# A two-layer attention and expert trunk: how unused blocks are skipped, when the expert rows are gathered, and on which engine the adaLN products are summed

## The chip, the cores and the metric

One core of a Trainium2 chip runs the kernel. The metric is the device time of one launch in microseconds (us). The kernel before takes 1823.37 us, the median of 3 runs (1820.4 to 1825.62).

## What is computed

The input is x, 512 tokens of 1024 features in float32, and a condition vector c of 1024. Cut to what matters:

```python
cond = silu(c)
for l in range(2):
    mod = cond @ w_ada[l] + b_ada[l]                  # 1024 x 6144: shifts, scales, gates
    sh_m, sc_m, g_m, sh_f, sc_f, g_f = split(mod, 6)
    h = rms_norm(x, g1[l]) * (1 + sc_m) + sh_m
    x = x + g_m * token_mixers(h)                     # four attention branches A, B, C, D, each gated
    h = rms_norm(x, g2[l]) * (1 + sc_f) + sh_f
    x = x + g_f * moe_ffn(h)                          # shared expert + top 2 of 16 experts
```

The products `cond @ w_ada[l]` are called the adaLN products here. The branches are forgetting attention (A), stick-breaking attention (B), latent attention (C) and band attention with a relative bias (D), each with 4 heads over 512 keys. `moe_ffn` sends every token to 2 of 16 experts of width 256 and adds the two results, weighted.

## The kernel before, in words

The program is written per engine, with semaphores between the engines by hand. Names: PE is TensorE, DVE is VectorE, ACT is ScalarE, POOL is GpSimd, SP is SyncE, which issues the loads of weights.

**Pieces.** `piece_list` sets the one order in which weights are loaded and used. A piece is up to 128x2048 numbers (1 MB) and goes into one of the raw slots. ACT rounds it to a high part (`w_hi`, L926), POOL or DVE makes the low part (`w_lo` = raw - high; POOL L1858 whole, L1862 in four quarters of 128x512; DVE L1690), and PE multiplies three times per tile (L454 to L456). `slot_of` and `before` say which slot a piece takes and whose end SP waits for.

**adaLN products.** The vector `mod` is needed in 48 columns of 128 per layer. The first 16 columns of layer 0 come ahead of everything, as 8 pieces of 1 MB (`ada_first`, `ada_first_sums`): pieces 0, 3 and 7 go through PE (`ADA_BY_PE`, L484), pieces 1, 4 and 6 are multiplied by POOL (`ADA_BY_POOL`, L1880), 2 and 5 by DVE (L1287), and DVE sums the 8 products of each of these five (L1289). PE adds over the partitions (L491). The other 80 columns (`ada_half` pieces of 512 KB, rows of 128 numbers) are spread over the 8 attention branches by `ada_during`, 12 in each branch of layer 0 and 8 in each of layer 1. For each, POOL multiplies (L1850, two instructions), DVE sums over the 8 chunks (`ada_sum`, L1310), PE adds over the partitions (`ada_later`, L500, in the bank `tr`) and DVE adds the bias (L1303).

**Attention.** `attend` runs 16 units (4 heads by 4 blocks of 128 queries), with the steps of three units interleaved: PE makes the scores of unit i, transposes the probabilities of unit i-2 into `tr` (L617), multiplies a part of the gates (`gate_part`, 12 matmuls), and weighs the values of unit i-2 (L625), for which it needs DVE's copy `probT` (L1511). DVE ends a unit with `ada_sum`.

**Experts.** Tokens are scattered to `x_rows` in blocks of 128 rows: one block for each of the 16 experts, and up to 7 overflow blocks (`EXTRA`) where an expert has more than 128 tokens; their number is in `used`, read from `blk_i`. Block j: PE transposes its rows, multiplies gate and up (`hidden`), transposes the product, multiplies down (`down`), DVE scales by the gate row (L1761) and ACT stores the block to `y_rows` (L1202). `from_block` is nested: its level j holds the gate and up work of block j and the down work of block j-1. `if_used` wraps the overflow work of each engine in a branch; the other side (L149 to L154) adds to every semaphore what the skipped work would have added:

```python
    with engine.Else():
        if compute:
            engine.drain().then_inc(*signals[0])
            signals = signals[1:]
        for sem, by in signals:
            engine.sem_inc(sem, by)
```

At the end POOL waits for the stores of blocks 21 and 22 (which, where they are not used, is the sum that these branches make) and issues eight gathers by row number (L1934), two for each of four tiles of tokens, into `gate` and `merged`; DVE adds each to x (L1771, L1774) and, in layer 0, norms the tiles for the next layer (`norm_tile`); at the end of layer 1 SP stores x. SP's first load of the next layer waits for `gathered1_2`.

## Time and profile before

| | before |
|---|---|
| median of 3 runs | 1823.37 us (1820.4 to 1825.62) |
| the profiled execution, its own time | 1824.03 us |
| its span from the first to the last instruction | 1822.2 us |
| mean granted TensorE clock | 0.951 |
| PE busy | 1601.8 us (88%) |
| DVE busy | 1051.0 us (58%) |
| ACT busy | 741.3 us (41%) |
| POOL busy | 846.5 us (46%) |
| DMA | 314.25 MB, mean 172 GB/s |

The span lies 1.8 us below the execution's own time. Busy means that an instruction of the engine ran; PE's overlapping weight loads are a track of their own (PEld). A wait is the idle time of an engine before an instruction, put down to what ended it.

### The profile page before, as it was taken

The page shows a single profiled execution, that of the slowest core. Times are in us where ns is not written, and L with a number is a line of the kernel's source. Part 1 is how long each engine was busy: PE and PEld are TensorE (multiplying, and loading weights), DVE is VectorE, ACT ScalarE, POOL GpSimd, SP SyncE. Part 2 cuts the span into 40 slices and gives each one's busy share as a digit, 9 for nine tenths or more (in the row PEclk, how much of TensorE's full clock was granted, in tenths as well). Part 3 has the DMA queues.
Part 4 walks back from the last instruction along what each step waited for, and adds up shares of the span by engine and source line. Part 5 has one row for each costly group of instructions (what it writes and reads, how often), then busy time and mean ns, then how long its engine had stood idle before and what let it go on. Part 6 is the DMA issues. An engine that isn't in the chain of part 4 may idle for free.

```text
span 1822.2 us, 23336 instructions
## 1 busy us (share of the span) xinstructions
PE 1601.8 (88%) x8880; PEld 1349.4 (74%) x8880; DVE 1051.0 (58%) x1794; ACT 741.3 (41%) x1035; POOL 846.5 (46%) x599
## 2 busy tenths in 40 slices
PE   5799998899999989999649999978999998899992
PEld 5687786678777768888538878766877776888881
DVE  5426548646666464777551444755465465477774
ACT  1323245433332242767333334553342224267660
POOL 2354455455575534444244435425547354434441
PEclk9999999999999998999879999889999999999996
DMA  8244354245554237899453233222332322889994
GB/s 290 70 137 146 125 150 151 84 139 177 171 157 143 69 114 267 313 382 379 167 182 93 84 117 90 85 72 87 118 120 92 116 70 72 292 289 382 382 361 163
DMA packets 249212, 314.25 MB, mean 172 GB/s; under 512 B 8448, under 2 KB 196480, under 8 KB 249088
## 3 DMA queue, kind: packets, MB, share of 16 engines
q1 hardware_dynamic: 231568, 255.38, 42.7%
q10 hardware_dynamic: 12368, 38.35, 5.5%
q0 software_dynamic: 5152, 18.88, 2.9%
q8 instruction: 76, 1.25, 0.3%
q14 instruction: 48, 0.39, 0.1%
HBM read 268.54 MB, written 44.04 MB: 172 GB/s over the span
## 4 chain that ended last, share of the span: by engine, by line
PE 53%; DVE 22%; POOL 7%; DMA 7%; ACT 6%; issue 5%; ACTq 1%; SPq 1%; DVEq 0%; POOLq 0%
PE pj L454 13%; PE pj L456 13%; PE pj L455 13%; PE ov L625 4%; DVE hT_lo L1690 4%; ACT hT_hi L926 3%; POOL w_lo L1862 2%; DMA raw<-in_w_in 2%; PE tr L617 2%; DVE val L1761 2%; POOL merged L1891 2%; DVE hT_lo L1714 2%; PE sc L609 2%; ACT w_hi L926 1%; DVE w_lo L1690 1%
## 5 line engine op out<-in xcount | busy, mean ns | idle before, releaser
L454 PE MATMUL pj<-w_hi,hT_hi 128*128 128x256 f32 (+3 forms) x1744 | 615.7, 353 | 23.9 <-POOL w_lo L1858 11.9
L1862 POOL TENSOR_TENSOR w_lo<-raw,w_hi 128x512 fp32r<-128x512 f32 (+2 forms) x304 | 391.5, 1321 | 468.4 <-ACT w_hi L926 468.4
L456 PE MATMUL pj<-w_hi,hT_lo 128*128 128x256 f32 (+3 forms) x1744 | 594.5, 341 | 0.0
L455 PE MATMUL pj<-w_lo,hT_hi 128*128 128x256 f32 (+3 forms) x1744 | 594.4, 341 | 0.0
L454 PEld LDWEIGHTS pj<-w_hi,hT_hi 128*128 128x128 f32 x1744 | 335.5, 192 | 80.9 <-POOL w_lo L1858 16.2
L456 PEld LDWEIGHTS pj<-w_hi,hT_lo 128*128 128x128 f32 x1744 | 333.9, 191 | 36.9
L455 PEld LDWEIGHTS pj<-w_lo,hT_hi 128*128 128x128 f32 x1744 | 334.9, 192 | 32.0 <-issue 0.5
L926 ACT ACTIVATE w_hi<-raw 128x2048 fp32r<-128x2048 f32 (+2 forms) x94 | 178.3, 1897 | 200.7 <-PE pj L456 136.1
L1850 POOL TENSOR_TENSOR raw<-raw,cond 128x512 f32<-128x512 f32 x160 | 168.0, 1074 | 108.3 <-DMA raw<-in_w_ada 108.3
L1310 DVE TENSOR_REDUCE ada_part<-raw 128x128 f32<-128x1024 f32 x80 | 158.8, 1986 | 3.8 <-POOL raw L1850 3.8
L1069 ACT ACTIVATE logit<-logit,mneg 128x128 f32<-128x128 f32 (+1 forms) x96 | 54.0, 563 | 217.7 <-DVE mneg L1494 217.6
L625 PE MATMUL ov<-val,probT 128*128 128x64 f32 x640 | 97.8, 285 | 29.1 <-DVE probT L1511 21.0
L625 PEld LDWEIGHTS ov<-val,probT 128*128 128x128 f32 x640 | 86.9, 198 | 38.3 <-DVE probT L1511 27.5
L1858 POOL TENSOR_TENSOR w_lo<-gate,w_hi 128x2048 fp32r<-128x2048 f32 x11 | 52.6, 4783 | 76.4 <-ACT w_hi L926 76.4
L1525 DVE TENSOR_SCALAR qn<-ov,rinv 128x64 f32<-128x64 f32 x96 | 27.2, 284 | 96.0 <-PE ov L625 94.5
L1891 POOL TENSOR_TENSOR merged<-merged,gate 128x512 f32<-128x512 f32 x48 | 59.9, 1284 | 36.7 <-DVE gate L1551 36.7
L454 PE MATMUL pj<-w_hi,oT_hi 128*128 128x512 f32 x160 | 70.0, 438 | 2.5 <-DVE proj L1725 2.5
L455 PE MATMUL pj<-w_lo,oT_hi 128*128 128x512 f32 x160 | 67.7, 423 | 0.0
L456 PE MATMUL pj<-w_hi,oT_lo 128*128 128x512 f32 x160 | 67.5, 422 | 0.0
L1858 POOL TENSOR_TENSOR w_lo<-raw,w_hi 128x2048 fp32r<-128x2048 f32 x9 | 43.4, 4819 | 51.1 <-ACT w_hi L926 51.1
L454 PE MATMUL pj<-hT_hi,oT_hi 128*128 128x512 f32 x136 | 55.6, 409 | 11.0 <-DVEq L151 5.7
L617 PE MATMUL tr<-const,logit 128*128 128x128 f32 x320 | 61.6, 291 | 1.2 <-ACT logit L1076 1.2
(322 smaller groups left out, 2590.8 us busy)
## 6 DMA issues: line engine op xcount, KB each, us to landing
raw<-in_w_in SPq DMA_DIRECT2D x48, 1024.0 KB, 6.2
raw<-in_w_ada SPq DMA_DIRECT2D x80, 512.0 KB, 4.0
y_rows<-val ACTq DMA_DIRECT2D x34, 512.0 KB, 6.9
x_rows<-mask SPq DMA_DIRECT2D x23, 512.0 KB, 7.9
raw<-in_e_up SPq DMA_DIRECT2D x11, 1024.0 KB, 13.8
gate<-in_e_up SPq DMA_DIRECT2D x11, 1024.0 KB, 14.3
gate<-in_e_gate SPq DMA_DIRECT2D x10, 1024.0 KB, 13.7
merged<-in_e_down SPq DMA_DIRECT2D x10, 1024.0 KB, 12.3
```

The source lines that it names most:

```text
L454: nc.tensor.matmul(dst, sta[0], mov[0], start=first, stop=False)
L455: nc.tensor.matmul(dst, sta[0], mov[1], start=False, stop=False)
L456: return nc.tensor.matmul(dst, sta[1], mov[0], start=False, stop=final)
L617: mm = nc.tensor.transpose(dst[:, s * P:(s + 1) * P], logit[u % 3][:, s * P:(s + 1) * P], ident)
L625: mm = nc.tensor.matmul(dst[:, 0:HD], probT[:, s * P:(s + 1) * P], val[b % 2][:, s, h * HD:(h + 1) * HD], start=s == 0, stop=s == t)
L926: nc.scalar.activation(whi(p), raws(p), ACT.Copy).then_inc(*ev("w_high", p))
L1310: nc.vector.tensor_reduce(ada_part[:], rawp(q).rearrange("p (k n) -> p n k", k=KC), AX.X, ALU.add).then_inc(*ev("ada_summed", q))
L1690: nc.vector.tensor_tensor(wlo(q), raws(q), whi(q).bitcast(F32), ALU.subtract).then_inc(*ev("w_low_by_dve", q))
L1850: ins = nc.gpsimd.tensor_tensor(w[:, k:k + 4], w[:, k:k + 4], cond[:, k:k + 4].unsqueeze(2).to_broadcast([P, 4, P]), ALU.mult)
L1858: ins = nc.gpsimd.tensor_tensor(wlo(p), raws(p), whi(p).bitcast(F32), ALU.subtract)
L1862: ins = nc.gpsimd.tensor_tensor(wlo(p)[:, i:i + n], raws(p)[:, i:i + n], whi(p)[:, i:i + n].bitcast(F32), ALU.subtract)
L1891: nc.gpsimd.tensor_tensor(m, m, g, ALU.add).then_inc(*ev("merged_ready", (l, b, t, n)))
```

## The change

It has four parts.

1. **Skipping.** An unused block is skipped in silence: no semaphore is added to. The overflow work of a layer counts on semaphores of its own (`scoped`), waits stand inside the branches, and each engine signals once that it has left the experts (`experts_left_by_pe`, `_dve`, `_act`, `_pool`). Several semaphores are merged under new names (`act_setup`, `dve_setup`, `high_made`). SP's overflow loads are nested like the blocks (`overflow`).
2. **Down pieces.** ACT rounds the down piece of block j at the end of level j, ahead of the store of block j-1, instead of at the start of level j+1.
3. **Gathers.** For each token the lower and the higher of its two row numbers are told apart (`order`, 12 small DVE instructions per layer, ahead of the expert blocks). The four gathers of the lower rows are issued when all blocks but the last are stored, into `early` (parts of `qT`, `qn` and the logit tiles, now one tensor `work`), and added to x first; the four of the higher rows follow the store of the last block.
4. **adaLN.** A piece holds fewer rows of w_ada and 512 columns (2 KB in a row). DVE multiplies and sums in one pass per chunk (`weigh`: a `tensor_scalar` for a fresh sum, `scalar_tensor_tensor` otherwise), four instructions for each of the first 8 pieces that it has (PE has 0, 3 and 6), two for each `ada_half` piece. POOL does none of it. PE and the bias addition come once in four pieces, with four columns.

The low parts in quarters on POOL stand in the kernel before as they do after (L1862).

```diff
-ADA_BY_PE, ADA_BY_POOL = (0, 3, 7), (1, 4, 6)
+ADA_BY_PE = (0, 3, 6)
...
-def if_used(cnt, engine, used, j, compute=True):
+def if_used(cnt, engine, used, l, j, otherwise=None):
...
-    first = len(cnt.signals)
+    outer, cnt.scope = cnt.scope, f"_over{l}"
     with engine.If(used > j - N_EXP):
         yield
-    totals = {}
-    for sem, by in cnt.signals[first:]:
-        totals[sem.num] = sem, by + totals.get(sem.num, (sem, 0))[1]
-    signals = list(totals.values())
-    with engine.Else():
-        if compute:
-            engine.drain().then_inc(*signals[0])
-            signals = signals[1:]
-        for sem, by in signals:
-            engine.sem_inc(sem, by)
+    if otherwise:
+        with engine.Else():
+            otherwise()
+    cnt.scope = outer
...
             def ada_later(l, n):
 
+                if n % 4 < 3:
+                    return
                 q = q_of["ada_half", l, n]
                 pe.wait_ge(*af("ada_summed", q))
                 dst = open_bank("tr", ("mod", l, n))
-                nc.tensor.matmul(dst[:, 0:1], ada_part[:], ones[:, 0:1], start=True, stop=True).then_inc(
-                    *ev("tr_full", ("mod", l, n)))
+                for j in range(4):
+                    mm = nc.tensor.matmul(dst[:, j:j + 1], ada_part[:, j * P:(j + 1) * P], ones[:, 0:1], start=True, stop=True)
+                mm.then_inc(*ev("tr_full", ("mod", l, n)))
...
                 from_block(0)
+                pe.drain().then_inc(*ev("experts_left_by_pe", l))
+                pe.wait_ge(*af("experts_left_by_act", l))
+                pe.wait_ge(*af("experts_left_by_dve", l))
+                last.clear()
...
-                            high_until(q_of["down_e", l, j - 1])
                             act.wait_ge(*af("tr_full", ("aT_e", l, j - 1)))
...
                         if j + 1 < BLOCKS:
                             high_until(q_of["up_e", l, j + 1])
+                        if j < BLOCKS:
+                            high_until(q_of["down_e", l, j])
                         if j >= 1:
                             y = y_blk[(j - 1) % 2]
...
+            def weigh(acc, w, k0, fresh, name):
+
+                for k in range(w.shape[1]):
+                    c = cond[:, k0 + k:k0 + k + 1]
+                    if fresh and k == 0:
+                        ins = nc.vector.tensor_scalar(acc, w[:, k, :], c, None, ALU.mult)
+                    else:
+                        ins = nc.vector.scalar_tensor_tensor(out=acc, in0=w[:, k, :], scalar=c, in1=acc, op0=ALU.mult, op1=ALU.add)
+                    sig = ev(*name) if k == w.shape[1] - 1 else ev("dve_step", (*name, k))
+                    ins.then_inc(*sig)
+                    dve.wait_ge(*(af(*name) if k == w.shape[1] - 1 else af("dve_step", (*name, k))))
...
             def ada_sum(l, n):
 
                 q = q_of["ada_half", l, n]
-                dve.wait_ge(*af("ada_weighed", q))
-                nc.vector.tensor_reduce(ada_part[:], rawp(q).rearrange("p (k n) -> p n k", k=KC), AX.X, ALU.add).then_inc(
-                    *ev("ada_summed", q))
+                dve.wait_ge(*af(f"raw{slot_of[q]}_loaded", q))
+                weigh(ada_part[:], rawp(q).rearrange("p (k n) -> p k n", k=2), n % 4 * 2, n % 4 == 0, ("ada_summed", q))
...
                 for t in range(NT):
                     xs = x[:, t, :]
-                    dve.wait_ge(*af(f"gathered0_{t}", l))
-                    step(nc.vector.scalar_tensor_tensor(out=xs, in0=gate[:, t, :], scalar=w_tok[:, 0, t:t + 1], in1=xs,
-                                                        op0=ALU.mult, op1=ALU.add), ("mix", l, t))
+                    dve.wait_ge(*af("gathered0", l))
+                    nc.vector.scalar_tensor_tensor(out=xs, in0=early[t], scalar=w_ord[:, 0, t:t + 1], in1=xs,
+                                                   op0=ALU.mult, op1=ALU.add).then_inc(*ev("dve_step", ("mixed", l, t)))
...
+                def end_of(blocks):
+
+                    for j in (blocks - 3, blocks - 2):
+                        pool.wait_ge(*af(f"y_stored{j % 2}", (l, j)))
+                    for t in range(NT):
+                        pool.indirect_dma_start(early[t], None, y_rows,
+                                                bass.IndirectOffsetOnAxis(ap=rows_o[:, 0, t:t + 1], axis=0)).then_inc(*gathered[t])
+                    j = blocks - 1
+                    pool.wait_ge(*af(f"y_stored{j % 2}", (l, j)))
+
                 def from_block(j):
 
-                    pool.wait_ge(*af("w_high", q_of["up_e", l, j]))
-                    with if_used(cnt, pool, used, j):
+                    with if_used(cnt, pool, used, l, j, otherwise=lambda: end_of(j)):
                         low_until(q_of["up_e", l, j])
                         if j + 1 < BLOCKS:
                             from_block(j + 1)
+                        else:
+                            end_of(BLOCKS)
...
-                for t in range(NT):
-                    for i in range(2):
-                        pool.indirect_dma_start((gate, merged)[i][:, t, :], None, y_rows,
-                                                bass.IndirectOffsetOnAxis(ap=rows_i[:, i, t:t + 1], axis=0)).then_inc(
-                            *ev(f"gathered{i}_{t}", l, 16))
+                for t in range(NT):
+                    pool.indirect_dma_start(gate[:, t, :], None, y_rows,
+                                            bass.IndirectOffsetOnAxis(ap=rows_o[:, 1, t:t + 1], axis=0)).then_inc(
+                        *ev(f"gathered1_{t}", l, 16))
```

Three places show how the instructions move. The first is DVE in branch A of layer 0, at two successive units: the copy of the transposed probabilities (`probT`, which is a part of `work` now), the end of the unit, and what stands between it and the next unit's scores. Before:

```order
L1511 COPY probT<-tr 128x256
L1303 TENSOR_TENSOR mod<-tr,cols 128x1
L1523 RECIPROCAL rinv<-rowsum 128x1
L1525 TENSOR_SCALAR qn<-ov,rinv 128x64
L1310 TENSOR_REDUCE ada_part<-raw 128x128
L1491 ISA logit,mmax<-sc,mask 128x128
```

And now:

```order
L1557 COPY work<-tr 128x256
L1569 RECIPROCAL rinv<-rowsum 128x1
L1571 TENSOR_SCALAR qn<-ov,rinv 128x64
L1320 SCALAR_TENSOR_TENSOR ada_part<-raw,cond,ada_part 128x512 x2
L1537 ISA work,mmax<-sc,mask 128x128
```

The reduction of 128x1024 numbers has become two accumulating instructions of 128x512, at the same place in the unit, and the addition of a bias is left in one unit of four only.

The second is POOL from its first low parts through branch A of layer 0. Before:

```order
L1862 TENSOR_TENSOR w_lo<-raw,w_hi 128x512 x8
L1862 TENSOR_TENSOR w_lo<-raw,w_hi 128x520 x4
L1862 TENSOR_TENSOR w_lo<-raw,w_hi 128x512 x16
L1850 TENSOR_TENSOR raw<-raw,cond 128x512 x4
L1862 TENSOR_TENSOR w_lo<-raw,w_hi 128x512 x4
L1850 TENSOR_TENSOR raw<-raw,cond 128x512 x6
L1862 TENSOR_TENSOR w_lo<-raw,w_hi 128x512 x4
L1850 TENSOR_TENSOR raw<-raw,cond 128x512 x6
```

And now:

```order
L1917 TENSOR_TENSOR w_lo<-raw,w_hi 128x512 x8
L1917 TENSOR_TENSOR w_lo<-raw,w_hi 128x520 x4
L1917 TENSOR_TENSOR w_lo<-raw,w_hi 128x512 x32
L1917 TENSOR_TENSOR w_lo<-raw,w_hi 128x416 x8
L1917 TENSOR_TENSOR w_lo<-raw,w_hi 128x512 x20
```

POOL's queue of the attention holds low parts alone.

The third is POOL at the end of the experts of a layer. Before, behind the other sides of the branches:

```order
L149 UNCONDITIONAL_BRANCH x7
L1934 DMA gate<-y_rows,rows_i 128x1024
L1934 DMA merged<-y_rows,rows_i 128x1024
L1934 DMA gate<-y_rows,rows_i 128x1024
L1934 DMA merged<-y_rows,rows_i 128x1024
L1934 DMA gate<-y_rows,rows_i 128x1024
L1934 DMA merged<-y_rows,rows_i 128x1024
L1934 DMA gate<-y_rows,rows_i 128x1024
L1934 DMA merged<-y_rows,rows_i 128x1024
```

And now, one of the other sides (there is one for each number of overflow blocks), and what follows them all:

```order
L1977 DMA qT<-y_rows,rows_o 128x1024
L1977 DMA qn<-y_rows,rows_o 128x1024
L1977 DMA work<-y_rows,rows_o 128x1024 x2
L157 UNCONDITIONAL_BRANCH
L1993 DMA gate<-y_rows,rows_o 128x1024 x4
```

Four of the eight gathers have moved ahead of the wait for the last store, and the other four go into `gate` alone.

## Rows read from the trace of the kernel before

**Rows 1.** The page, busy time by engine (us, share of the span, instructions)
```profile
PE 1601.8 (88%) x8880; PEld 1349.4 (74%) x8880; DVE 1051.0 (58%) x1794; ACT 741.3 (41%) x1035; POOL 846.5 (46%) x599
```

**Rows 2.** Windows of A and B: stretch, us, busy PE PEld DVE ACT POOL, clock, DMA
```profile
147.00:217.00 70.00, 64.99 (x347) 52.28 (x346) 43.95 (x112) 22.00 (x43) 39.28 (x36) 0.99 0.56 174
257.00:350.00 93.00, 77.43 (x362) 60.41 (x362) 71.50 (x107) 52.36 (x95) 45.87 (x36) 0.90 0.42 132
...
1024.00:1091.00 67.00, 63.98 (x340) 52.31 (x339) 36.05 (x105) 22.69 (x43) 31.26 (x28) 0.99 0.37 120
1131.00:1225.00 94.00, 78.83 (x353) 61.57 (x352) 66.68 (x100) 52.72 (x94) 37.51 (x28) 0.86 0.26 86
```

**Rows 3.** Waits of PE over the whole span (us in total, times, longest)
```profile
PE ov L625 <- DVE probT L1511: 21.0, 22, 2.3
PE tr L500 <- DVE probT L1511: 17.7, 14, 3.7
```

**Rows 4.** Groups of instructions by line (busy us, mean ns of one, idle before)
```profile
L1850 POOL TENSOR_TENSOR raw<-raw,cond 128x512 f32<-128x512 f32 x160 | 168.0, 1074 | 108.3 <-DMA raw<-in_w_ada 108.3
L1310 DVE TENSOR_REDUCE ada_part<-raw 128x128 f32<-128x1024 f32 x80 | 158.8, 1986 | 3.8 <-POOL raw L1850 3.8
...
L500 PE MATMUL tr<-const,ada_part 128*128 128x1 f32 x160 | 24.9, 225 | 17.8 <-DVE probT L1511 17.7
...
L1303 DVE TENSOR_TENSOR mod<-tr,cols 128x1 f32<-128x1 f32 x80 | 12.7, 158 | 62.2 <-PE tr L500 62.2
```

**Rows 5.** Timeline of the start (start us, us, engine, line): POOL, DVE, PE
```profile
32.96 3.60 POOL L1880 TENSOR_TENSOR qT<-qT,cond 128x2048 f32<-128x2048 f32 x1 [2.41 <-DMA qT<-in_w_ada]
...
47.48 3.71 DVE L1289 TENSOR_REDUCE gate<-qT 128x256 f32<-128x2048 f32 x1
...
35.95 6.98 PE L484 MATMUL pj<-cond,aux 128*128 128x1 f32 x32 [5.06 <-DMA aux<-in_w_ada]
42.79 3.55 PE L491 MATMUL pj<-const,gate 128*128 128x1 f32 x16
51.25 1.02 PE L491 MATMUL pj<-const,gate 128*128 128x1 f32 x4 [4.90 <-DVE gate L1289]
```

**Rows 6.** Timeline around 720 us: DVE additions in SBUF beside a POOL subtraction
```profile
717.81 4.38 DVE L1729 TENSOR_TENSOR x_res<-x_res,proj 128x512 f32<-128x512 f32 x1
...
724.15 0.69 DVE L1729 TENSOR_TENSOR x_res<-x_res,proj 128x512 f32<-128x512 f32 x1
...
716.59 5.06 POOL L1858 TENSOR_TENSOR hT_lo<-raw,hT_hi 128x2048 fp32r<-128x2048 f32 x1
```

**Rows 7.** Timeline of the end of layer 0: last store, first and last gather, last addition
```profile
902.95 0.33 ACTq L1202 DMA_DIRECT2D y_rows<-val  x1
...
908.31 0.98 POOL L1934 DMA_INDIRECT gate<-y_rows,rows_i  x1 [23.18 <-ACTq L154]
...
917.62 1.04 POOL L1934 DMA_INDIRECT merged<-y_rows,rows_i  x1 [0.30 <-issue]
...
926.32 1.28 DVE L1774 SCALAR_TENSOR_TENSOR x_res<-merged,w_tok,x_res 128x1024 f32<-128x1024 f32 x1
```

**Rows 8.** Timeline of the end of layer 1: the last down block, its store, gathers, additions
```profile
1784.49 1.91 ACT L926 ACTIVATE hT_hi<-raw 128x2048 fp32r<-128x2048 f32 x1 [4.00 <-DVE val L1761]
...
1794.83 0.33 ACTq L1202 DMA_DIRECT2D y_rows<-val  x1
...
1798.78 0.98 POOL L1934 DMA_INDIRECT gate<-y_rows,rows_i  x1 [22.06 <-DMA y_rows<-val]
...
1803.12 1.28 DVE L1771 SCALAR_TENSOR_TENSOR x_res<-gate,w_tok,x_res 128x1024 f32<-128x1024 f32 x1 [8.44 <-DMA gate<-y_rows,rows_i]
...
1817.86 1.28 DVE L1774 SCALAR_TENSOR_TENSOR x_res<-merged,w_tok,x_res 128x1024 f32<-128x1024 f32 x1 [1.27 <-DMA merged<-y_rows,rows_i]
```

**Rows 9.** A window of the expert blocks of layer 1
```profile
1620.00:1680.00 60.00, 58.56 (x404) 52.23 (x405) 47.00 (x48) 40.62 (x41) 27.16 (x7) 1.00 1.06 381
```

**Rows 10.** Timeline of DVE just ahead of the expert blocks of layer 0
```profile
730.38 1.29 DVE L1714 TENSOR_TENSOR hT_lo<-sc,hT_hi 128x512 fp32r<-128x512 f32 x2 [0.22 <-ACT hT_hi L1126]
```

More of the change, by code:

```diff
@@ L383, in block_of, with leaves @@
             return pieces[q][2] if pieces[q][0].endswith("_e") else 0
+        def leaves(p, q):
+            return p is not None and pieces[p][0].endswith("_e") and not (
+                pieces[q][0].endswith("_e") and pieces[q][1] == pieces[p][1])
         def pe_done(q):
@@ L1839, in _ @@
             made = [0]
-            mine = [q for q in range(len(pieces)) if pieces[q][0] == "ada_half" or is_split[q] and not low_by_dve(q)]
+            mine = [q for q in range(len(pieces)) if is_split[q] and not low_by_dve(q)]
             def low_until(q, used=None):
@@ L2001, in _, with load @@
             lent, used = set(), None
[L2002 removed]
+            def load(q):
                 kind, l, what = pieces[q]
[L2004 to L2005 removed]
                 for p in before[q]:
[L2007 removed]
+                    if leaves(p, q):
+                        for engine in ("dve", "pool"):
+                            sp.wait_ge(*af(f"experts_left_by_{engine}", pieces[p][1]))
+                    else:
+                        sp.wait_ge(*af(*raw_free(p)))
                 if kind == "in" and l > 0 and what[0] == A:
@@ L2019, in _ @@
                         sp.wait_ge(*af("rows_scattered", l))
-                if kind == "gate_e" and what == N_EXP:
-                    used = sp.value_load(blk_i[0:1, EXTRA:EXTRA + 1], min_val=0, max_val=EXTRA)
-                with if_used(cnt, sp, used, block_of(q), compute=False):
-                    parts = weights(q)
-                    for i, (dst, src) in enumerate(parts):
-                        name = f"raw{slot_of[q]}_loaded"
-                        sp.dma_start(dst, src).then_inc(*(ev(name, q, 16) if i == len(parts) - 1 else part(name, q, 16)))
+                parts = weights(q)
+                for i, (dst, src) in enumerate(parts):
+                    name = f"raw{slot_of[q]}_loaded"
+                    sp.dma_start(dst, src).then_inc(*(ev(name, q, 16) if i == len(parts) - 1 else part(name, q, 16)))
                 if (kind, l) == ("gate", 0):
@@ L2030, in _, with overflow @@
                         zero_rows(j)
+            def overflow(l, j):
+                with if_used(cnt, sp, used, l, j - 1):
+                    if j < BLOCKS:
+                        with if_used(cnt, sp, used, l, j):
+                            load(q_of["gate_e", l, j])
+                            load(q_of["up_e", l, j])
+                    load(q_of["down_e", l, j - 1])
+                    if j < BLOCKS:
+                        overflow(l, j + 1)
+            for q in range(len(pieces)):
+                kind, l, what = pieces[q]
+                if kind == "gate_e" and what == N_EXP:
+                    sp.wait_ge(*af("experts_known", l))
+                    used = sp.value_load(blk_i[0:1, EXTRA:EXTRA + 1], min_val=0, max_val=EXTRA)
+                    overflow(l, N_EXP)
+                if kind.endswith("_e") and what >= N_EXP or kind == "down_e" and what == N_EXP - 1:
+                    continue
+                load(q)
             for t in range(NT):
```

343 lines of the change are left out of this document (183 added, 160 removed).

## The prediction

> **What bounds the kernel now.** Read the busy times first [rows 1]: PE is busy 88% of the span, so only some 220 us of it can be won by better timing, and the question is in which stages PE stands idle. The windows by stage come next. In a branch like A PE is busy 65.0 of 70 us and 64.0 of 67 us; in B, where DVE has more to do per unit, 77.4 of 93 and 78.8 of 94, with the granted clock down to 0.90 and 0.86, so part of B ran at the lower of TensorE's two levels (1.2 instead of 2.4 GHz) [rows 2]. PE's waits name the partner: 21.0 + 17.7 = 38.7 us for DVE's copy of the transposed probabilities [rows 3]. In the expert blocks PE is busy 58.6 of 60 us while DMA moves 381 GB/s, so nothing is to be won inside them [rows 9]. Between the stages PE is empty: at the start until 52 us, after each layer's last block, and at the very end, where only gathers, additions and the store of x are left [rows 5, 7, 8]. The change aims at the attention and at these gaps.
>
> **The change, part by part.** The sum is made against the profiled execution, 1824.0 us, which is 0.7 above the median 1823.4.
>
> *The start.* Before, DVE ended its last reduction at 51.2 us and PE's last two columns came at 52.3 [rows 5]. Now DVE has 5 pieces of 4 instructions; one of 128x1024 takes 1.28 [rows 8], so one of 128x512 some 0.64, and a piece 2.6 instead of 3.7 alone or more with its product. DVE then ends near 41 and PE becomes the last: piece 6 lands at 32.96 (that is what POOL waited for), its products take 6.98 as the third piece's did, to 39.9, and 16 columns follow where there were 10: 8 columns took 3.55, so 16 take 7.1, to 47.0. Three added additions of 0.16 and a wait make 0.6. That is 52.3 - 47.6 = -4.7. Bounds: 0 (PE's columns and loads later than I think) and -10 (DVE's end, 41, sets it).
>
> *adaLN in the attention.* POOL loses 168.0 us of work and DVE goes from 1.99 to 2 x 0.64 = 1.28 per piece, 56 us over 80 pieces, and from 80 additions of 0.158 to 20, 9.5 us more [rows 4, 8]. PE's two matmuls per column stay (0.45 a piece); they come in fours. How much of this reaches the path? In A, twelve pieces took 70 us and eight 67 [rows 2]: 0.75 per piece, 0.45 of it PE's own, so 0.3 is all that can be won in the 60 pieces of A, C and D: 18 us. B took as long with 8 pieces as with 12, so there the pieces decide little. Against it stands a price. A DVE instruction whose operands all lie in SBUF took 4.38 us instead of 0.69 beside a POOL subtraction: from 717.81 it ended at 722.2, just after POOL's at 721.65 [rows 6]. The old reduction has one SBUF operand and kept its mean of 1.99; the new accumulation reads two. POOL's low part in quarters is some 1.3 each, so a held piece loses up to 2 x 1.3 = 2.6. Without the adaLN products POOL is busy 31.3 - 8 x 2.15 = 14 of 67 us [rows 2, 4], 21%; 17 of 80 pieces held cost DVE 44 of the 56 us. So I take half of the 18 us, -9, and -5 for both B together, a sixth of their 31 us of idle PE: -14. Bounds: -38.7 (all of PE's waits for that copy [rows 3]) and 0 or above (the rival below).
>
> By the Trainium skill (SBUF — State Buffer, Who interferes with whom) a VectorE instruction with two SBUF inputs and a GpSimd instruction that reads SBUF shut each other out for the whole of whichever starts first, and a reduction never contends. Taken alone, that rule speaks against this change; rows 6 agree with it.
>
> *The added `order`.* Twelve small DVE instructions of 0.158 [rows 4] stand before the blocks, 1.9 us a layer, where DVE had 0.22 us of idle [rows 10]. Block 1's low part is late by 1.7; PE hides part of it behind its other wait. I take +1 a layer, +2 (bounds 0 and 4).
>
> *Skipping and the down piece.* Inside the steady blocks both cost and give nothing, since PE and DMA fill them [rows 9]. At the last block ACT rounds the down piece without waiting for DVE's scaling of the block before: it had been idle 4.00 us to that wait [rows 8]; the part won is one DVE instruction of 0.7 and ACT's store, 1 to 1.7 us; I take -1.5 a layer. In layer 0, with seven blocks unused, POOL's first gather came 5.4 us after the issue of the last store (908.31 against 902.95), and was released by ACT's semaphore additions; in layer 1 3.95 us, released by the store [rows 7, 8]. The silence is worth -1.4, in layer 0 alone.
>
> *The gathers.* In layer 1 the first addition comes 4.3 us after the first gather and the eighth 14.7 us later, 2.1 us a gather [rows 8]. With four left: 4.3 + 3 x 2.1 = 10.6 instead of 19.1, -8.5. Layer 0 has 18.0 us between first gather and last addition [rows 7]; four fewer give -8.4, and DVE's norm of the first tiles, now in the way of the last addition, takes 1.5 back. The early gathers move 2 MB just when the last store is under way. If it passes them, this costs 0; if it waits them out, 4 x 2.1 = 8.4. Between 3.95 us for the whole store and that, I take 2 a layer, because they start several us before it. Layer 1: -8.5 + 2 - 1.5 = -8.0. Layer 0: -8.4 + 1.5 + 2 - 1.5 - 1.4 = -7.8.
>
> **Sum:** -4.7 - 14 + 2 - 8.0 - 7.8 = -32.5 us. 1824.0 - 32.5 = 1791.5, and 1791 by the runs' median.
>
> **The rivals.**
>
> *Attention won in full.* DVE's lateness sets the unit time, in B above all, and POOL's products also held DVE's scans and additions there. For it: PE idle 31 us in the two B, and a clock that would stay up [rows 2]. Against it: B did not gain from four pieces fewer. All 38.7 us of rows 3 gone: 1791 - 25 = 1766. Chance 0.17.
>
> *Nothing won in the attention.* PE fills A, C and D and the held accumulations eat what DVE saves: 1791 + 14 = 1805. Chance 0.20.
>
> *The tail is moved, not shortened.* The last store waits behind the early gathers, 8.4 instead of 2 in both layers: 1791 + 13 = 1804. For it: the gathers already come 2.1 us apart while POOL issues them every 1.3 (917.62 - 908.31 for seven) [rows 7], so DMA is what they wait for. Chance 0.12. 
>
> *Slower: accumulations held by the quarters.* ACT rounds a gate piece in every fourth unit and POOL's four quarters follow at once, now that nothing else stands in its queue, and a piece waits at the end of nearly every unit. If half of the 80 pieces meet them, DVE loses 40 x 2.6 = 104 and saves 56; with two thirds of the 48 on the path, +32 instead of -14: 1791 + 46 = 1837. It beats the 18.5 us that the other parts give when more than some 32 pieces are held. Against it: a share of 21% of POOL's time, and PE's 12 gate matmuls per unit as slack. Chance 0.06.
>
> **How the numbers follow.** My forecast has 0.45. Its own bounds and the first three rivals span 1762 to 1814; the two rivals that cost 13 to 14 us may come together, 1818, which I leave out with the slower one. A measurement of this kernel can tell about 0.3%, 5.5 us, from no change; only the slower rival or several mishaps at once reach there. Faster 0.93, same 0.02, slower 0.05.
>
> **What would show it.** In the profile after: PE's last adaLN column of the start near 47 us; the accumulations at 0.64 us each and no POOL instruction on w_ada; single ones of 1.3 to 2 us beside POOL's quarters, some 30 or fewer of the 160; PE's waits for the copy of the probabilities under 30 us; A of layer 0 shorter by 2 us, B by 2 to 3; four gathers before the last store and four after, the last addition near 11 us after the first of these; in layer 0 the first late gather released by a store, not by ACT's semaphores. The forecast is wrong if held accumulations number over 60, if the last store takes over 8 us to land, or if the first columns still end at 52 us.

## The result, and the profile after

The changed kernel takes 1808.84 us (median of 5 runs, 1806.20 to 1811.48) beside 1823.37 (in five runs 1820.40 to 1829.46): the ratio is 0.992 [0.9898, 0.9942], 14.5 us faster. I had forecast 1791, so less than half of the gain came. The profiled execution took 1810.33 us, with a span of 1808.5; all stages below are measured against the 1822.2 us of the span before, a gain of 13.7.

The page's first part (us, share of the span, instructions), then waits of PE over the whole span (us, times, longest):

```profile
PE 1617.9 (89%) x8892; PEld 1359.8 (75%) x8892; DVE 1057.1 (58%) x1854; ACT 745.7 (41%) x1035; POOL 676.1 (37%) x436
```
```profile
PE ov L654 <- DVE work L1557: 29.7, 33, 3.4
...
PE tr L529 <- DVE work L1557: 6.4, 10, 1.9
```

POOL is 170 us less busy, which are its 168 us of products [rows 4], and DVE is as busy as before (1057 against 1051 [rows 1]). PE, which does the same products, is busy **16 us longer** than before. That line is the first hint: TensorE worked slower, it did not only wait. PE's waits for the copy of the probabilities are 36.1 us, against 38.7 [rows 3], not under 30.

Both kernels issue the same 2136 triples of matmuls (the three products per tile), so the k-th triple of one can be set beside the k-th of the other. How far the changed kernel is ahead at a triple is called its lead. The table has the change of the lead over each stretch, worked out from the traces (us, minus is faster; the last column is the experiment `e3_columns_after`, below). The cuts lie at the last triple ahead of A's attention, the first of the shared expert (behind the router) and the first of the fourth block, the same in both layers:

```
stretch                              forecast    changed    e3
start, to A's attention                -4.7        -7.9    -6.6
attention to router, layer 0           } -14       +1.8   -10.7
attention to router, layer 1           }           +3.1    -7.4
shared expert into blocks, layer 0     } +2        +0.2    -0.4
shared expert into blocks, layer 1     }           +0.9    +1.5
blocks, tail, to A of layer 1          -7.8        -6.7    -4.5
blocks and tail, layer 1               -8.0        -5.1    -7.3
sum                                   -32.5       -13.7   -35.4
```

Most stretches differ by 2 to 3 us from one run to another where the code is the same. The attention differs by more: in two of the runs below whose edits lie outside it (gathers behind the last store, ordering moved) it measures +2.3 and -4.0, where this trace has +4.9. So it gave nothing that can be told, where I had -14, and that is the one miss that counts. By branches of layer 0, A is 0.7 us longer (2 shorter forecast), B 3.4 shorter (2 to 3), C 0.3 shorter and D 3.1 longer.

*Start.* Timeline of the changed kernel, PE (start, us, line):

```profile
31.78 6.98 PE L509 MATMUL pj<-cond,qT 128*128 128x1 f32 x32 [6.28 <-DMA qT<-in_w_ada]
38.62 6.97 PE L517 MATMUL pj<-const,gate 128*128 128x1 f32 x32
```

PE is the last, as forecast, and its last column comes at 45.6 us instead of 52.3 [rows 5]; I had said 47.

*Where the attention stands.* The end of branch A of layer 0 on PE, and windows over the same stretch (us, PE PEld DVE ACT POOL busy, clock, DMA share, GB/s):

```profile
200.83 1.02 PE L529 MATMUL tr<-const,ada_part 128*128 128x1 f32 x8 [0.28 <-DVE work L1557]
201.72 0.64 PE L654 MATMUL ov<-val,work 128*128 128x64 f32 x4
202.20 0.52 PE L646 MATMUL tr<-const,work 128*128 128x128 f32 x3
203.37 1.54 PE L654 MATMUL ov<-val,work 128*128 128x64 f32 x6 [0.65 <-DVE work L1557]
204.70 1.06 PE L646 MATMUL tr<-const,work 128*128 128x128 f32 x4
206.55 1.97 PE L654 MATMUL ov<-val,work 128*128 128x64 f32 x8 [0.78 <-DVE work L1557]
```
```profile
198.00:203.00 5.00, 4.44 (x27) 3.45 (x25) 3.38 (x9) 2.22 (x6) 5.00 (x4) 1.00 0.49 164
203.00:208.00 5.00, 3.85 (x17) 3.45 (x18) 1.43 (x5) 0.00 (x0) 0.04 (x1) 0.54 0.54 178
208.00:213.00 5.00, 4.35 (x14) 3.56 (x14) 0.98 (x2) 2.08 (x2) 0.55 (x1) 0.50 0.02 3
```

Ahead of the last two units PE now does four adaLN columns in a row (1.02 us). Then the granted clock falls to the lower of its two levels, 1.2 GHz, and stays there over the weighings of the last two units and well into the output projection, until about 213.6. The same place in the kernel before:

```profile
211.31 0.88 PE L625 MATMUL ov<-val,probT 128*128 128x64 f32 x6 [0.65 <-DVE probT L1511]
212.02 0.61 PE L617 MATMUL tr<-const,logit 128*128 128x128 f32 x4
213.41 1.10 PE L625 MATMUL ov<-val,probT 128*128 128x64 f32 x8 [0.78 <-DVE probT L1511]
```
```profile
209.00:214.00 5.00, 3.57 (x27) 2.97 (x27) 2.41 (x9) 1.32 (x3) 2.47 (x3) 1.00 0.82 235
214.00:219.00 5.00, 4.35 (x17) 3.58 (x17) 0.97 (x2) 2.08 (x2) 0.91 (x1) 0.66 0.29 109
```

The waits are the same (0.65, 0.78); eight weighings take 1.97 instead of 1.10 us. Before, the clock fell only at about 215 and was back by 219. From the products of the last gate unit to those of the output projection the changed kernel loses 3.6 us of its lead in A, 3.2 in C and 3.8 in D of layer 0, and 3.4 and 3.6 in A and C of layer 1. The units ahead of the ends did gain: in layer 0 the lead is 5.5 us behind A and 12.4 at the last gate unit of C.

*Held accumulations.* The group of them (busy, mean ns of one), and one that is held beside POOL's quarters:

```profile
L1320 DVE SCALAR_TENSOR_TENSOR ada_part<-raw,cond,ada_part 128x512 f32<-128x512 f32 x140 | 127.5, 911 | 2.8
```
```profile
197.77 1.67 DVE L1320 SCALAR_TENSOR_TENSOR ada_part<-raw,cond,ada_part 128x512 f32<-128x512 f32 x1
...
197.44 5.60 POOL L1917 TENSOR_TENSOR w_lo<-raw,w_hi 128x512 fp32r<-128x512 f32 x4 [15.34 <-ACT w_hi L960]
```

Unheld it takes 0.75 us, held 1.2 to 1.7. Of the 160 adaLN instructions of the attention (140 accumulations and the 20 that begin a group), 28 took more than 1.0 us; over 0.78 they cost 22 us together.

*The added ordering.* DVE ahead of the blocks of layer 0, its last instruction and what follows:

```profile
723.67 0.16 DVE L1746 TENSOR_TENSOR w_ord<-work 128x4 f32<-128x4 f32 x1
724.77 1.29 DVE L1775 TENSOR_TENSOR hT_lo<-sc,hT_hi 128x512 fp32r<-128x512 f32 x2 [0.94 <-ACT hT_hi L1160]
```

The twelve instructions took 1.45 us (from 722.38), and behind them DVE still stood idle 0.94 us for ACT.

*The down piece.* The first product of the last down block of layer 1, before and now:

```profile
1789.38 0.79 PE L454 MATMUL pj<-hT_hi,oT_hi 128*128 128x512 f32 x1 [5.71 <-DVEq L151]
```
```profile
1780.93 0.77 PE L478 MATMUL pj<-hT_hi,oT_hi 128*128 128x512 f32 x1 [4.55 <-DVE hT_lo L1751]
```

The lead is 6.6 us at the triples just ahead of this product and 8.4 at it. That is 1.8 us won; at the same place of layer 0 it is 1.2, growing to 1.4. ACT starts to round the piece 8.2 us earlier than before (1776.27 against 1784.49 [rows 8]), 1.6 more than the lead, so the win comes from there. All eleven experiments on the changed kernel show the same step, 1.8 or 1.9 and 1.1 to 1.2.

*Tail.* The end of layer 1: the last down piece, the last store, POOL's early and late gathers (the first and the fourth of each), additions:

```profile
1776.27 1.91 ACT L960 ACTIVATE hT_hi<-raw 128x2048 fp32r<-128x2048 f32 x1 [2.47 <-PE pj L480]
...
1786.08 0.33 ACTq L1235 DMA_DIRECT2D y_rows<-val  x1
```
```profile
1780.38 0.98 POOL L1977 DMA_INDIRECT qT<-y_rows,rows_o  x1 [10.17 <-DMA y_rows<-val]
...
1784.16 0.94 POOL L1977 DMA_INDIRECT work<-y_rows,rows_o  x1 [0.30 <-issue]
1793.31 1.00 POOL L1993 DMA_INDIRECT gate<-y_rows,rows_o  x1 [8.21 <-DMA y_rows<-val]
...
1797.09 0.94 POOL L1993 DMA_INDIRECT gate<-y_rows,rows_o  x1 [0.31 <-issue]
```
```profile
1803.15 1.28 DVE L1838 SCALAR_TENSOR_TENSOR x_res<-gate,w_ord,x_res 128x1024 f32<-128x1024 f32 x1 [0.76 <-DMA gate<-y_rows,rows_o]
```

From the last store to the end of the last addition it is now 18.35 us (1786.08 to 1804.43), before 24.3 [rows 8]. The store itself takes 7.2 us to release the gathers instead of 3.95: the early gathers cost it 3.3. In layer 0 the two figures are 20.3 and 24.6 us, the store takes 7.3, and the first late gather (901.97) is released by the store, no longer by ACT's semaphores [rows 7]. Layer 1 shows less gain in the table than its tail gave, because in this trace 3.4 us were lost in two late blocks: at 1738.1 PE waited 2.3 us for a low part of POOL, and the clock stood at 0.72 from 1740 to 1745. The lead of e3 doesn't move there.

### The profile page after: what moved, and what is told of

The parts are those of the page before. It is cut to its first block, busy times and chain, and to the rows that moved or that the text cites. A ratio compares the mean times of both kernels' runs of the same rounds, so it can differ in the third digit from the quotient of the medians.

```text
span 1808.5 us, 23008 instructions
## 1 busy us (share of the span) xinstructions
PE 1617.9 (89%) x8892; PEld 1359.8 (75%) x8892; DVE 1057.1 (58%) x1854; ACT 745.7 (41%) x1035; POOL 676.1 (37%) x436
## 4 chain that ended last, share of the span: by engine, by line
PE 55%; DVE 18%; POOL 11%; DMA 7%; ACT 5%; issue 5%; ACTq 0%; DVEq 0%; POOLq 0%; SPq 0%
PE pj L478 14%; PE pj L480 13%; PE pj L479 13%; POOL w_lo L1913 6%; PE ov L654 5%; DVE ada_part L1320 3%; ACT w_hi L960 3%; DMA aux<-in_e_up 2%; PE tr L646 2%; POOL merged L1941 2%; POOL w_lo L1917 1%; PE sc L638 1%; DVE aux L1548 1%; DVE x_res L1790 1%; DVE work L1557 1%
## 5 line engine op out<-in xcount | busy, mean ns | idle before, releaser
L1917 POOL TENSOR_TENSOR w_lo<-raw,w_hi 128x512 fp32r<-128x512 f32 (+2 forms) x304 | 398.8, 1345 | 765.0 <-ACT w_hi L960 725.0
L478 PE MATMUL pj<-w_hi,hT_hi 128*128 128x256 f32 (+3 forms) x1744 | 613.7, 352 | 24.5 <-POOL w_lo L1913 11.1
L654 PEld LDWEIGHTS ov<-val,work 128*128 128x128 f32 x640 | 96.7, 213 | 57.3 <-DVE work L1557 45.1
L1103 ACT ACTIVATE work<-work,mneg 128x128 f32<-128x128 f32 (+1 forms) x96 | 54.0, 563 | 206.1 <-DVE mneg L1540 206.1
L654 PE MATMUL ov<-val,work 128*128 128x64 f32 x640 | 103.3, 298 | 34.0 <-DVE work L1557 29.7
L1320 DVE SCALAR_TENSOR_TENSOR ada_part<-raw,cond,ada_part 128x512 f32<-128x512 f32 x140 | 127.5, 911 | 2.8
L1557 DVE COPY work<-tr 128x128 f32<-128x128 f32 (+3 forms) x128 | 61.8, 483 | 4.0 <-PE tr L646 3.9
L646 PE MATMUL tr<-const,work 128*128 128x128 f32 x320 | 63.6, 300 | 0.0
```

Source lines behind the costliest of these rows:

```text
L478: nc.tensor.matmul(dst, sta[0], mov[0], start=first, stop=False)
L646: mm = nc.tensor.transpose(dst[:, s * P:(s + 1) * P], logit[u % 3][:, s * P:(s + 1) * P], ident)
L654: mm = nc.tensor.matmul(dst[:, 0:HD], probT[:, s * P:(s + 1) * P], val[b % 2][:, s, h * HD:(h + 1) * HD], start=s == 0, stop=s == t)
L1103: nc.scalar.activation(logit[i % 3][:, 0:w], logit[i % 3][:, 0:w], ACT.Exp, bias=mneg[:, i % 4:i % 4 + 1], accum_out=rowsum[:, i % 4:i % 4 ...
L1320: ins = nc.vector.scalar_tensor_tensor(out=acc, in0=w[:, k, :], scalar=c, in1=acc, op0=ALU.mult, op1=ALU.add)
L1557: nc.vector.tensor_copy(probT[:, 0:w], bank["tr"][:, 0:w]).then_inc(*ev("tr_free", (l, b, j)))
```

## The experiments

Ratios are against the kernel before, timed on the same chip. "Less" and "more" compare medians with the changed kernel's 1808.8. The experiments ran on three chips, where the kernel before had medians of 1822.6 to 1825.4 us, so some 2 us of such a difference can be the chip's. Where the interval of a ratio overlaps the changed kernel's [0.9898, 0.9942], the difference by itself isn't shown.

**The adaLN step of the attention as before.** The edit takes back the layout of the pieces, POOL's products, DVE's reduction and the single columns:

```
-                for j in range(4):
-                    mm = nc.tensor.matmul(dst[:, j:j + 1], ada_part[:, j * P:(j + 1) * P], ones[:, 0:1], start=True, stop=True)
+                nc.tensor.matmul(dst[:, 0:1], ada_part[:, 0:P], ones[:, 0:1], start=True, stop=True).then_inc(
...
-                weigh(ada_part[:], rawp(q).rearrange("p (k n) -> p k n", k=2), n % 4 * 2, n % 4 == 0, ("ada_summed", q))
+                nc.vector.tensor_reduce(ada_part[:, 0:P], rawp(q).rearrange("p (k n) -> p n k", k=KC), AX.X, ALU.add).then_inc(
```

> The changed kernel with the adaLN pieces of the attention handled as before (pieces of 128 columns, GpSimd's two products, DVE's reduction, one column and one addition per piece); all else as changed. Main theory (the attention gives nothing: set beside each other matrix product by matrix product, the two traces differ by +1.6 us over both attentions, from +4.9 down to -2 by where one cuts): 1804 to 1809 us, and the branches' ends keep TensorE's clock up again. Rival 1 (the attention did win my 14 us and some other part lost them): 1823. Rival 2 (held accumulations cost much more than what they save, the old form is far better): 1798 or less.

Measured: 1806.57 us, 0.9902 [0.988, 0.9923], which overlaps the interval of the changed kernel. The new adaLN step of the attention as it is written gives nothing; rival 1 of the expectation, which had it win 14, is out. At the end of A there is one column again, and the clock stays at 1.00 in every 5 us from 193 to 218, where the changed kernel had 0.54 and 0.50.

**Only the last four columns moved.**

```
                         for a in ada_during(l, b, i, i + 1):
-                            ada_later(*a)
+                            if a != ada_during(l, b, 0, 99)[-1]:
+                                ada_later(*a)
...
                     branch(l, b)
+                    ada_later(*ada_during(l, b, 0, 99)[-1])
```

(the same on DVE for the addition)

> Only PE's last four adaLN columns of each branch and DVE's addition of them move, behind the branch's output projection; the accumulations stay where they are. If the four columns in the last units are what takes the clock down: 5 to 10 us less than the changed kernel, 1799 to 1804, and the last weighing of the values at 1.1 us again instead of 1.97. If the accumulation that is held there (2.4 us) is the cause: within 3 us of 1809 and still 1.97. If holding everywhere counts: within 2 us of 1809.

Measured: **1787.54 us, 0.9814 [0.9785, 0.9842], 21.3 less**, twice what I expected. Timeline of PE at the end of A, and windows:

```profile
203.53 0.88 PE L654 MATMUL ov<-val,work 128*128 128x64 f32 x6 [0.65 <-DVE work L1559]
204.25 0.61 PE L646 MATMUL tr<-const,work 128*128 128x128 f32 x4
205.63 1.11 PE L654 MATMUL ov<-val,work 128*128 128x64 f32 x8 [0.78 <-DVE work L1559]
```
```profile
203.00:208.00 5.00, 3.04 (x23) 2.69 (x24) 1.87 (x6) 0.00 (x0) 1.19 (x1) 1.00 0.83 281
208.00:213.00 5.00, 5.00 (x17) 3.92 (x16) 0.69 (x1) 2.08 (x2) 2.79 (x3) 0.66 0.03 11
```

The accumulation in front of these units is still held (two take 2.57 us), the waits are the same 0.65 and 0.78, and the eight weighings are back at 1.11. The mean granted clock over the span goes from 0.943 to 0.958; since the lower level is half of the upper, that is, as an estimate, 11.4% of 1808.5 = 206 us at the lower level against 8.4% of 1786.8 = 150. So the columns in the last units, and not the held piece, bring the clock down there. Of the 21 us, the ends of A, C and D in layer 0 and of A and C in layer 1 give 3.3 to 4.9 each, and the other three 3.3 together. The attention of this run gains 18 us over the kernel before, more than my 14.

**The same columns left in place, other work beside them.** The last gate unit's twelve matmuls are spread over the last three units (in B over two, since ACT there waits for the gate before its last exponential):

```
-                for k in range(4):
+                for k in (range(4) if i < 15 else part):
...
+                        else:
+                            gate_part(l, b, 15, ((2, 3), ())[i - 16] if b == B else (i - 14,))
```

> PE's twelve gate matmuls of a branch's last unit are spread over the last three units (in B over two); the four adaLN columns stay where they are. PE has the same work. Main theory (TensorE's granted clock falls because the last units hold little for it but waits and single columns): the last weighing back at 1.1 us, the clock's fall shorter or gone, and 10 to 20 us less than the changed kernel, 1789 to 1799. Rival (the four columns cost their own 1.0 us in a chain that PE alone sets, and the clock is a sideshow): 0 to -5 from filled waits, 1804 to 1809.

Measured: 1796.90 us, 0.9844 [0.9816, 0.9872], 11.9 less, within what I expected. The eight weighings take 1.23, not 1.1, and the clock still falls, but it is back by 208, where the changed kernel had it low until 213.6:

```profile
203.00:208.00 5.00, 4.52 (x22) 4.00 (x21) 1.40 (x5) 0.60 (x1) 0.00 (x0) 0.66 0.55 171
208.00:213.00 5.00, 4.83 (x23) 4.04 (x24) 1.26 (x2) 2.08 (x2) 2.00 (x2) 1.00 0.01 3
```

That PE became faster here with the same work in the same number of units is what the rival, columns that merely cost their own 1.0 us, doesn't explain.

**Every piece earlier.**

```
-    steps = [2 + m * 15 // each for m in range(each)]
+    steps = [1 + m * 13 // each for m in range(each)]
```

> Every adaLN piece one to three units earlier (the last of a branch is summed for unit 12 instead of 15), so that the last accumulations and the last four columns are no longer in the branch's last units. Main theory (the branch ends give back what the units win: in the changed kernel PE's granted clock falls about 10 us before the end of the last unit of A and C and stays down until the next projection, +2.7 and +3.2 us each, some 13 us over eight branches): 8 to 12 us less than the changed kernel, 1797 to 1801 us. Rival (held accumulations take the saving wherever they stand): within 3 us of 1809.

Measured: 1837.17 us, 1.0076 [1.0055, 1.0097]: 28 **more**. Triple by triple the two layers go opposite ways: up to the end of layer 0 it is 37 us behind the changed kernel, and in layer 1 it takes 15 back. In layer 0 there are twelve pieces a branch, the pieces stand ahead of the next gate piece in SP's queue, and waits from 140 to 560 us, most of layer 0's attention, show what came late:

```profile
ACT w_hi L960 <- DMA raw<-in_w_in: 71.0, 13, 10.8
...
PE pj L478 <- POOL w_lo L1917: 22.5, 8, 4.2
```

In the changed kernel the two are 29.7 and 1.0 us in the same window. With eight pieces (layer 1) the gate weights still come in time, and an empty end is worth more than the columns' move alone (10.5 there). My expectation had left the loads out.

**GpSimd's low parts in eighths, and in one piece.** The first of the two has this edit, the second divides by 1:

```
-                            n = width(p) // 4
+                            n = width(p) // 8
```

> GpSimd's low parts in eighths (256 elements, some 0.65 us each) instead of quarters (1.35 us). Rival theory (an accumulation is held for the rest of a quarter, about 30 of 140 are): the held ones lose half, 30 x 0.65 = 20 us of DVE, and if DVE is on the path half of that comes out, -7 to -10: 1800. Main theory (the loss sits at the branch ends, where one piece of four is held): 0 to -3, 1806 to 1809; eight starts instead of four may cost GpSimd 0.5 us a piece, which nothing waits for.

> The other way round from the eighths: GpSimd makes each low part of the attention's weights in one instruction (some 5.4 us) instead of four quarters. If an accumulation is held until the GpSimd instruction beside it ends, the holds grow to as much as 5 us each and the price grows with the length of one instruction: eighths took 8 us less, so 10 to 20 us more than the changed kernel, 1819 to 1829. If the holds don't matter to the path (eighths won by something else): within 4 us of 1809.

Measured: eighths 1800.89 us, 0.9882 [0.9854, 0.991], 8.0 less; whole 1842.32 us, 1.009 [1.0061, 1.012], 33 **more**, so that the changed kernel would be slower than the one before. The 8 us are the rival's number, not my main theory's (0 to 3), but the interval just overlaps the changed kernel's, so they are not shown by themselves; the 33 are, and they are more than the 10 to 20 that I expected. In eighths the 160 instructions lose 15 us instead of 22. In one piece they lose only 30, so it is less this sum that costs 33 us than the place: by the triples 28 of the 33 us are lost in layer 0's attention, and in A, C and D the unit from the last adaLN piece on lasts 9.5 us instead of 5.4. DVE, POOL and PE there, in A:

```profile
198.74 5.85 DVE L1320 SCALAR_TENSOR_TENSOR ada_part<-raw,cond,ada_part 128x512 f32<-128x512 f32 x2
```
```profile
199.46 4.58 POOL L1917 TENSOR_TENSOR w_lo<-raw,w_hi 128x2048 fp32r<-128x2048 f32 x1 [16.18 <-ACT w_hi L960]
```
```profile
205.99 1.84 PE L529 MATMUL tr<-const,ada_part 128*128 128x1 f32 x8 [3.69 <-DVE work L1557]
207.69 1.09 PE L654 MATMUL ov<-val,work 128*128 128x64 f32 x4
```

One accumulation of 5.07 us ends behind POOL's single 4.58 us instruction, the copy of the probabilities comes late, PE waits 3.69 us, and then even the columns run at the lower level (1.84 for 1.02). Hold and clock add up at the same unit.

**Eighths in the kernel before.**

> The kernel before, with GpSimd's low parts in eighths and nothing else. If the 8 us that the eighths gave in the changed kernel were taken from held adaLN accumulations: 0 to -3 here, since its adaLN step is a reduction with the mean of 1.99 us that rows 4 show, and GpSimd's products (1.07 us) stay as they are: 1821 to 1824. If shorter GpSimd instructions help DVE's other work (the additions and scans of B) as much: -6 to -8, 1816.

Measured: 1831.57 us, 1.0028 [1.0005, 1.0051]. Shorter GpSimd instructions don't help where the adaLN sum is a reduction; the kernel is some 5 us slower, outside both of my cases, and why isn't shown. What the eighths win in the changed kernel, if they win by themselves, is therefore tied to the new accumulations.

**The gathers behind the last store.**

```
+                    j = blocks - 1
+                    pool.wait_ge(*af(f"y_stored{j % 2}", (l, j)))
                     for t in range(NT):
                         pool.indirect_dma_start(early[t], None, y_rows,
                                                 bass.IndirectOffsetOnAxis(ap=rows_o[:, 0, t:t + 1], axis=0)).then_inc(*gathered[t])
-                    j = blocks - 1
-                    pool.wait_ge(*af(f"y_stored{j % 2}", (l, j)))
```

> The changed kernel with its first four gathers issued behind the last store instead of ahead of it, in both layers; everything else of the tail stays. My term (early gathers worth 8.5 less 2 of contention a layer): 13 us more, 1822. Rival (tail moved, not shortened: the store waits behind the gathers for as long as they take): 1809 to 1811. The comparison of the two traces has -6.8 us at the end of layer 0 and -5.1 at the end of layer 1 for all edits of the tail together, so 1818 to 1822 is what I look for.

Measured: 1819.97 us, 0.997 [0.9952, 0.9989], 11.1 more. By triples the end of layer 0 loses 6.9 us and that of layer 1 5.4. My expectation was 6.5 a layer. The rival of a tail that is moved and not shortened is out. The last store now takes 3.75 us (1791.51 to the first gather at 1795.26) again. The end of layer 0 in this run, ACT's last store and POOL's first gather:

```profile
893.65 0.33 ACTq L1235 DMA_DIRECT2D y_rows<-val  x1
```
```profile
897.39 0.97 POOL L1979 DMA_INDIRECT qT<-y_rows,rows_o  x1 [20.76 <-DMA y_rows<-val]
```

That is 3.74 us where the kernel before took 5.36 [rows 7]. With the early gathers gone, the silence of the skipped blocks is all of the change that bears on this step, so it is worth 1.6 us.

**The ordering moved into the fourth block.**

```
-                order(l)
...
+                        if j == 3:
+                            order(l)
```

> The twelve small DVE instructions that sort each token's two rows move from just ahead of the expert blocks into the fourth block. The comparison has +3.0 us at the start of the blocks of layer 0 and +1.2 in layer 1, against my +1 a layer. If that is the price of these instructions on the path: 3 to 5 us less than the changed kernel, 1804 to 1806. If DVE's delay there is hidden and the step has another cause (the transfers of the blocks): within 2 us of 1809.

Measured: 1802.04 us, 0.9877 [0.9849, 0.9905], 6.8 less, with an interval that just overlaps that of the changed kernel. The triples put the gain in both attentions, which the edit doesn't touch; from the shared expert into the blocks they have +0.5 and +1.4, no less than the +0.2 and +0.9 with the ordering in its place. The 0.94 us of idle behind the ordering says the same: it is covered by ACT. The +3 of layer 0 that the expectation speaks of comes from a cut inside the shared expert. PE's output projection there takes 7.3 us (715.24 to 722.50) instead of 5.7 (722.94 to 728.65), but the products ahead of it had gained 3.1 us. The lower clock level only stands at other places of the stretch: the kernel before has 0.66 from 680 to 690 and 0.83 from 710 to 720, the changed one 0.89 from 670 to 680, 0.94 from 680 to 690 and 0.83 from 710 to 720.

**Combinations.** Columns behind the projection, eighths, and in layer 1 the earlier steps:

> The last four columns and their addition behind the projection (21 us less than the changed kernel), GpSimd's low parts in eighths (8 us less), and in layer 1, which has eight pieces a branch, every piece one to three units earlier (layer 1 alone took 14.8 us less with it, against 10.5 for the columns alone). If these add: 1787.5 - 5 to 8 - 4 = 1776 to 1779. If eighths and columns win the same time at the branch ends: 1784 to 1787.

> The combination with the ordering of rows in the fourth block alone. In its own run that gave -6.8 us, of which the matrix products of the two traces put only 2 us at the start of the blocks and more in the attention, which the edit doesn't touch. If it is a price on the path: 1769 to 1774. If it was chance of that run: 1776, within 3.

> The combination (columns behind the projection, eighths, earlier pieces in layer 1; 1775.8) with the last gate unit's matmuls spread over three units and the ordering of rows in the fourth block. The clock at the branch ends is already back, so the spreading can only fill waits of 0.6 to 0.8 us, two or three a branch: -4 to -8; the ordering -2 to -7 as in its own run. Sum 1763 to 1770. If both only repeat what the columns gave: 1776, within 3.

Measured: 1775.80 us (0.9722 [0.9695, 0.9749]); with the ordering in the fourth block 1772.90 (0.9715 [0.9687, 0.9744]), no difference that can be told, so the ordering's 6.8 us did not repeat (the 2.9 fit both cases of the expectation); with the gate matmuls spread as well **1757.65 us, 0.9637 [0.9609, 0.9665]**, 51 less than the changed kernel and 66 less than before. The parts add, and the spreading wins 15 us where I expected 4 to 8. The end of A in this last kernel:

```profile
198.00:203.00 5.00, 3.94 (x26) 3.00 (x25) 3.14 (x10) 1.73 (x5) 5.00 (x8) 1.00 0.53 170
203.00:208.00 5.00, 4.27 (x24) 3.32 (x24) 1.74 (x4) 2.41 (x3) 0.43 (x1) 1.00 0.55 174
208.00:213.00 5.00, 5.00 (x23) 4.00 (x22) 2.75 (x4) 0.27 (x1) 4.65 (x8) 1.00 0.00 0
```

The clock doesn't fall at all there.

## Why the prediction missed

**The failed step is the adaLN term of the attention, -14 us; it measured +4.9 in the profiled run, and +2.3 and -4.0 in two others with the same attention.** Three of its parts:

- *PE's columns.* I wrote that "PE's two matmuls per column stay (0.45 a piece); they come in fours" and costed the fours at nothing. That is the error. The last four came just ahead of the two units that have no gate matmuls, and TensorE's clock then fell ahead of the last but one weighing instead of behind the last. With the columns moved, the same kernel gains 18 us in the attention.
- *What DVE saves.* The accumulation takes 0.75 us unheld, not 0.64 (which was half of a 128x1024 one), so a piece takes 1.5, not 1.28. Over 80 pieces DVE's adaLN work in the attention falls from 158.8 to 138.3 us, 20 less; I had 56 less 44 for holds, 12.
- *Holds.* I allowed 17 pieces of two accumulations, 44 us. There were 28 instructions, 22 us: the number was near, the size was half. That one piece costs 33 us, and the longest accumulation goes from 1.67 to 5.07 us with it and to 1.32 in eighths, shows the hold to be real, and the place to matter more than the sum. The Trainium skill (SBUF — State Buffer, Who interferes with whom) has a VectorE instruction with two SBUF inputs shut out for the whole of a GpSimd instruction that reads SBUF and started first. The 5.07 us beside the 4.58 agree. It also says that on trn2 a reduction never contends. The kernel before agrees: its 80 reductions took 1.92 to 2.08 us each, and with GpSimd's eighths 1.90 to 2.07.

The other steps, in the order of the sum:

- *Start*: -4.7 forecast, -7.9 in this run and -4.5 to -8.2 in the others. DVE and POOL are off the end as forecast; the mechanism held, its size was mostly low.
- *Ordering*: +2 forecast. The whole stretch from the shared expert into the blocks has +0.2 and +0.9, and with the ordering moved it is no shorter: its own price is too small to tell.
- *The down piece*: -1.5 a layer forecast; the lead grows by 1.8 us at the last down products of layer 1 and by 1.2 to 1.4 in layer 0: right.
- *Silence*: -1.4 in layer 0 forecast. With the early gathers out of the way, store to gather takes 3.74 us instead of 5.36, which is 1.6: right.
- *Gathers*: first late gather to the start of the last addition 9.84 us in layer 1 (10.6 forecast). The store is delayed by 3.3, not 2. The run without early gathers loses 6.9 and 5.4, where the sum had 4.9 in layer 0 (8.4 less 2 and 1.5) and 6.5 in layer 1: near in the sum.
- *Rivals*: the one with nothing won in the attention (1805, 0.20) is what happened by its number, but not by its reason, since it named PE's full load and the holds. The slower rival, held accumulations, was judged by their number; what makes it true is the length of one GpSimd instruction at the last gate unit, and in one piece the kernel is slower than before.

The stated range, 1762 to 1814, holds the 1808.8, but no working in the prediction leads to its upper end, and less than half of the forecast gain came.

What is open: what it is about the four columns at that place that brings the clock down; whether eighths by themselves win anything; and why the spreading of the gate matmuls is worth 15 us in the combination against 12 alone.

## What to carry to other kernels

Gathering small TensorE steps into a larger one costs nothing in busy time and may still cost the clock: look in the trace at what stands around the place, and put such a step behind dense products, never ahead of units that already wait. Where PE's own busy time rises with the same instructions, read the granted clock by windows before looking for waits. Where a VectorE accumulation takes the place of a reduction, look for the longest GpSimd instruction that can stand beside it, above all at a stage's end, and cut that one.

## What the runs showed of the hardware that was not expected

- Four adaLN columns (eight matmuls of one column, 1.02 us) ahead of two thin units moved the fall of the clock from behind the last weighing (213.41, full clock; slower from about 215) to ahead of the one before it (203.37, at 1.54 for 0.88), and it lasted ten microseconds instead of four. Moved behind the projection, they cost nothing that shows.
- Over the span the lower level held for 206 us in the changed kernel, 150 with the columns moved and 137 in the best one (1761.0 us at 0.961), all three estimated from the mean granted clock; 56 us fewer of it came with 21 us less.
- The same matmuls at another place made the kernel faster (1808.8 to 1796.9, 1772.9 to 1757.7): twelve gate matmuls, spread over three units, stand where PE had waited 0.65 and 0.78 us, and the clock at the end of A stays low for a shorter time, or with the columns moved too doesn't fall.
